# Root of a head norm during differential attention: eleven VectorE operations, or an addition and a power on GpSimd

**Profiler page.** One profiled execution on the slowest core, in us unless ns is written; L12 is line 12 of the kernel. 1 busy time (PEld: TensorE's weight loads), 2 busy tenths in 40 slices (PEclk: granted clock), 3 DMA queues, 4 the chain that ended last, 5 costly groups with the idle time before them and its releaser, 6 DMA issues.

```text
span 2277.1 us, 28476 instructions
## 1 busy us (share of the span) xinstructions
PE 2248.6 (99%) x11656; PEld 1827.9 (80%) x11663; DVE 1236.2 (54%) x1487; ACT 777.3 (34%) x1022; POOL 155.1 (7%) x109
## 2 busy tenths in 40 slices
PE   9999999999999999999998999999999999999999
PEld 7888888878888888887876788888876868888888
DVE  6434446597543355575567554354468864544443
ACT  4222234244422223353147322122334573212221
POOL 2000001030100000020000100000101201000000
PEclk9999999999999999999999999999999999999999
DMA  5223323210323222232320232322233201322322
GB/s 188 92 92 108 95 78 99 93 61 20 102 92 111 87 97 92 87 98 93 111 69 7 74 110 88 98 93 91 87 107 86 64 20 61 106 92 94 108 87 82
DMA packets 193299, 200.55 MB, mean 88 GB/s; under 512 B 6338, under 2 KB 187346, under 8 KB 193204
## 3 DMA queue, kind: packets, MB, share of 16 engines
q1 hardware_dynamic: 193204, 199.22, 27.5%
HBM read 191.93 MB, written 2.10 MB: 85 GB/s over the span
## 4 chain that ended last, share of the span: by engine, by line
PE 92%; DVE 5%; ACT 1%; issue 1%; DMA 0%; POOL 0%; DVEq 0%; ACTq 0%
PE psum L665 91%; DVE sm L2441 1%; PE psum L1146 0%; PE psum L1154 0%; DVE free_h L1922 0%; DVE w_lo L295 0%; DVE free_x L1919 0%; DVE rstd L1937 0%; DVE free_x L2567 0%; ACT free_h L1430 0%; DVE sm L2565 0%; DVE sm L2267 0%; ACT sq L1430 0%; DVE rs_hi L2041 0%; PE psum L897 0%
## 5 line engine op out<-in xcount | busy, mean ns | idle before, releaser
L665 PE MATMUL psum<-xg_lo,w_hi 128*128 128x512 f32 (+1 forms) x1576 | 608.4, 388 | 0.4 <-ACT free_x L1430 0.4
L665 PE MATMUL psum<-xg_hi,w_hi 128*128 128x512 f32 (+1 forms) x1528 | 595.8, 390 | 3.9 <-DVE xg_lo L1919 1.6
L665 PE MATMUL psum<-xg_hi,w_lo 128*128 128x512 f32 (+1 forms) x1528 | 592.9, 388 | 0.0
L287 ACT ACTIVATE w_hi<-w_raw 128x2048 fp32r<-128x2048 f32 (+1 forms) x178 | 338.7, 1903 | 479.2 <-PE psum L665 479.2
L295 DVE TENSOR_TENSOR w_lo<-w_raw,w_hi 128x2048 fp32r<-128x2048 f32 (+1 forms) x176 | 403.6, 2293 | 162.2 <-ACT w_hi L287 158.9
L665 PE MATMUL psum<-h_hi,w_hi 128*128 128x512 f32 x1144 | 451.5, 395 | 0.3 <-DVE h_lo L1919 0.3
L665 PE MATMUL psum<-h_hi,w_lo 128*128 128x512 f32 x1144 | 445.6, 390 | 0.0
L665 PE MATMUL psum<-h_lo,w_hi 128*128 128x512 f32 x1144 | 445.5, 389 | 0.0
L665 PEld LDWEIGHTS psum<-xg_lo,w_hi 128*128 128x128 f32 x1576 | 295.5, 188 | 62.7 <-ACT free_x L1430 1.4
L665 PEld LDWEIGHTS psum<-xg_hi,w_hi 128*128 128x128 f32 x1528 | 286.9, 188 | 67.6 <-issue 3.4
L665 PEld LDWEIGHTS psum<-xg_hi,w_lo 128*128 128x128 f32 x1528 | 286.9, 188 | 59.1
(11 more groups left out here) (303 smaller groups left out, 2101.6 us busy)
## 6 DMA issues: line engine op xcount, KB each, us to landing
w_raw<-in_mlp_w SPq DMA_DIRECT2D x64, 1024.0 KB, 5.3
w_raw<-in_ffn_w_gate SPq DMA_DIRECT2D x21, 1024.0 KB, 5.3
w_raw<-in_ffn_w_up SPq DMA_DIRECT2D x21, 1024.0 KB, 5.3
w_raw<-in_ffn_w_down SPq DMA_DIRECT2D x16, 1024.0 KB, 5.2
w_raw<-in_diff_w_in SPq DMA_DIRECT2D x12, 1024.0 KB, 5.1
w_raw<-in_w_in SPq DMA_DIRECT2D x9, 1024.0 KB, 5.2
w_raw<-in_dsa_w_in SPq DMA_DIRECT2D x9, 1024.0 KB, 5.2
w_raw<-in_ffn_w_down SPq DMA_DIRECT2D x8, 768.0 KB, 4.5
```

The costliest lines, as they stand in the source:

```text
L287: e.activation(w_hi[:, c % 2, 0:n], w_raw[:, c % 2, 0:n], ACT.Copy).then_inc(sem("hi_done"), 1)
L665: return pe.matmul(out, lhsT, rhs, start=start, stop=stop)
```

**Old kernel.**

- median of 3 runs: 2281.23 us (2280.76 to 2281.34)
- profiled execution: 2278.85 us, its span 2277.1 us
- TensorE matmul busy: 2248.6 us (99%)
- VectorE busy: 1236.2 us (54%)
- ScalarE busy: 777.3 us (34%)
- GpSimd busy: 155.1 us (7%), 109 instructions

**Task.**

```python
def rms_norm(x, g=None):
    y = xf * lax.rsqrt(jnp.mean(xf * xf, axis=-1, keepdims=True) + NORM_EPS)
    ...
def block(args):
    s = jnp.einsum('bqhcd,bkhcd->bhcqk', qb, k)
    p = jax.nn.softmax(jnp.where(mask, s, -jnp.inf), axis=-1)
    a = p[:, :, 0] - lam * p[:, :, 1]
    return jnp.einsum('bhqk,bkhe->bqhe', a, v)
o = rms_norm(o, subln_g) * (1.0 - lam_init)
return o.reshape(B, S, H * DIFF_V_DIM) @ w_out
```

**Patch.** The seed and the Newton steps leave VectorE's stream. GpSimd, which has nothing else between its multiplication for the last rotated keys and the squares of the next norm, waits for the copy of unit 21, adds the epsilon in place and raises the sum to the power -1/2 into `rs_sq`, with an exponent tile made by a memset. The consumer at unit 27 waits for the power.

```diff
+        minus_half = sb("minus_half", [P, 1])
...
-            def sua_seed():
-                dve.wait_ge(*use("a2", "_ptc", 22))
-                ts(sua_stat, sua_stat, eps_rest, None, ALU.add).then_inc(use("sua", "_rms")[0], 1)
-                dve.wait_ge(*use("sua", "_rms", 1))
-                link(ts(rs_sq[:].bitcast(I32), sua_stat.bitcast(I32), -0.5, 1597463007.0, ALU.mult, ALU.add))
-            def sua_newton():
-                t = buf_d[:, 1, 0:P]
-                link(tt(t, rs_sq[:], rs_sq[:], ALU.mult))
-                link(stt(t, t, -0.5, sua_stat, ALU.mult, ALU.mult))
-                link(stt(rs_sq[:], t, 1.5, rs_sq[:], ALU.add, ALU.mult))
...
-                if u == 23:
-                    sua_seed()
-                if u in (24, 25, 26):
-                    sua_newton()
                 if u == 27:
                     gn_rsqrt("sua")
...
             for r in range(4):
                 pack_cos(r)
+            pool.memset(minus_half[:], -0.5).then_inc(sem("minus_half"), 1)
+            pool.wait_ge(*use("a2", "_ptc", 22))
+            pool.tensor_scalar(sua_stat, sua_stat, eps_rest, None, ALU.add).then_inc(sem("sua_eps"), 1)
+            pool.wait_ge(sem("minus_half"), 1)
+            pool.wait_ge(sem("sua_eps"), 1)
+            pool.tensor_tensor(rs_sq[:], sua_stat, minus_half[:].to_broadcast([P, P]), ALU.pow).then_inc(use("sua", "_rms")[0], 1)
             fin(5)
```

**Outcome.** New time over old: 1.0035, so close to no change.

The changed kernel takes 2288.26 us in the median of 8 runs (2286.58 to 2292.74), the kernel before 2281.28 us beside it (8 runs): 7.0 us more, ratio 1.0035 with a 95% interval of 1.0026 to 1.0044, which is clear of noise. The profiled execution took 2286.58 us, its span 2284.8 us against 2277.1 us before. The forecast was 2278.7 us.

A forecast was written before the change was run, and what follows sets the result against it. VectorE was taken to set the pace in units 23 to 27; about 3.4 us removed, partly returned as waits for TensorE, counted as 2.5 us gained: 2281.23 less 2.5 gives 2278.7 us, range 2277.0 to 2289.0.

The forecast's parts named there:

- the price of the power: GpSimd's power of 128 elements a partition: no row shows it, so an open term; some 10 us left, 78 ns an element.
- the likeliest case: Whole kernel: 2281.23 less 2.5, 2278.7 us, if the power comes in time; within 0.2% had chance 0.60.
- The room: GpSimd from input ready at 1217.45 to VectorE wanting the root at about 1228.3: a power up to 10 us costs nothing.
- The gain: VectorE, units 23 to 27: eleven small operations removed, about 3.4 us, some returning as waits for TensorE; 2.5 us counted.
- the 1228.3 us that were forecast: When VectorE, with 3.4 us less to do, would want the root, instead of at 1231.71.
- The guess on the clock: Between 1228 and 1238 the granted clock was 0.84; a shorter stall may keep it higher; no separate size given.
- The other side that was named: Power takes some 20 us, VectorE stands 10 us at unit 27, TensorE starves; about 2289 us, about one in three.

**Why the prediction was wrong.**

**The main cause.** The one power operation of GpSimd on a 128x128 tile takes 20.75 us. Its input is ready at about 1217.6 us. VectorE wants its result at 1229.6 us, at unit 27, to split the root into a high and a low half, and stands in its order for 9.62 us, with the combinations and maxima of the next units behind it; TensorE gets nothing to do for 11.72 us. That is the loss: with a multiplication of the same operands in place of the power, and nothing else changed, the kernel took 2277.92 us (0.9992 of the kernel before beside it) against 2288.26 us with the power (1.0035), and VectorE found the result there when it came.

**The step that failed** is the price of the power. The prediction said that no row showed it, and let the likeliest case rest on its fitting into some 10 us, 78 ns an element of a partition, where a GpSimd addition takes 2.5 ns. That comparison bounds nothing: the power of 128 columns costs 162 ns an element, some 64 times that addition. With 64 of the 128 columns it took 10.56 us and with one column 0.56 us, so it is paid by the element, 159 ns for each beyond a fixed part of about 0.4 us, and not once at the first use.

**The room was right.** The prediction held that a power of up to 10 us costs nothing. With a power of only 64 of the 128 columns, which took 10.56 us, the result was there half a microsecond before VectorE came, and the kernel took 2277.85 us (ratio 0.9988, 0.9978 to 0.9997), as with the multiplication. The room, from the start of the power to VectorE's coming, was 11.07 us there.

**The gain was about right in size.** 2.5 us were counted for taking eleven operations, some 3.4 us, out of VectorE's stream. Take the stretch from VectorE's maximum of unit 24 to its first addition to the residual: with the multiplication it lasts 42.83 us, in the kernel before 45.41 us, 2.58 us more. The medians say 2.0 us (2277.92 against 2279.88 us, ratio 0.9992, 0.9983 to 1.0002), close to the edge of what the runs resolve. Of the 2.58 us, 2.34 us lie ahead of the split of the root (11.02 us from the start of the stretch with the multiplication, 13.36 us before). Most of what is missing to 3.4 us comes back as waits for TensorE, 0.26 and 0.61 us ahead of the maxima of units 27 and 28 in the traces after the change and with the multiplication; so VectorE came at 1229.6 us and not at the 1228.3 us that were forecast.

**The guess on the clock** was that a shorter stall may keep it higher. With the multiplication the granted clock was 1.00, the 2.4 GHz level, between 1228 and 1238 us, where it had been 0.84. But the stall in that stretch was no shorter: TensorE waited 1.99 us for the combination of unit 28, against 1.80 us before; what had gone were the waits of 0.81 and 0.50 us ahead of it, and one of 1.05 us had become 0.47 us. Which of them kept the clock up stays open. It was worth little: behind the split TensorE was busy for 1.40 us less (26.88 against 28.28 us), and that part of the stretch was 0.24 us shorter (31.81 against 32.05 us).

**The sum as measured.** In the stretch just named, VectorE's split of the root moves from 13.36 us behind the start in the kernel before (1218.35 to 1231.71) to 20.73 us in the kernel after (1218.48 to 1239.21), 7.37 us later: 2.25 us of work and order gained, 9.62 us of waiting lost. The stretch as a whole grows by 7.73 us, the medians by 7.0 us. Most of the other 0.36 us is the lower clock right behind the gap: TensorE's four transposes of unit 28 took 1.11 us there, 0.83 us at the same place before the change, where the clock fell too, and 0.66 us at the full clock.

**The other side that was named** was this one, with a power of some 20 us, a wait of 10 us, a fall of the clock and 2289 us. Its mechanism came out: 20.75 us, 9.62 us and 2288.26 us. That its 20 us came so close is luck, since no row gave it. The range, 2277.0 to 2289.0 us, held both sides, but this side had only one case in three; with no row for the one operation on which everything hung, it deserved at least as much weight as the case in which the power fits.

**Where the result is used counts.** With the power left at 20.75 us but its use moved from unit 27 behind unit 31, no maximum stands behind the wait, and the kernel took 2281.32 us (ratio 1.0004, 0.9995 to 1.0014): the loss goes, and no gain is left, since VectorE still waits 4.43 us there.

**What to carry to other kernels.**

Fewer instructions are not less time: eleven small VectorE operations, 3.4 us in all, did what an addition and a power of GpSimd took 0.61 and 20.75 us for. Moving work to an idle engine is worth the time that it frees on the busy one, as long as the result is there before the busy engine comes to its wait; compare the duration with that room, and where no row has the operation's price, give both outcomes equal weight or measure it on a tile of one column and of half the columns. If the result must come late, let its consumer stand where nothing else is queued behind the wait.

**What the runs showed of the hardware.**

- A power with a tensor as its exponent on GpSimd, here -1/2: 0.56 us for 128x1, 10.56 us for 128x64, 20.75 and 20.77 us for 128x128. Other exponents were not run. The addition of a scalar took 0.61 us and the multiplication of two operands 0.40 us on the same 128x128 tile. The Trainium skill (GPSIMD Engine Reference, section "Elementwise — side-by-side cycle accounting") gives about 2.6 cycles an element for operations of two inputs, which is an estimate of 2.2 ns at the 1.2 GHz that the page gives for the engine's clock. The additions of 128x512 here, 1.30 us or 2.5 ns an element, are near that, and the power is not.
- The long power did not visibly slow VectorE beside it. A maximum of 128x768, which reads PSUM, took 0.96 us with the power running and 0.96 us with the multiplication long done; a combination of 128x512 from two tiles of SBUF took 0.75 us with the power running (at 1221.97) and 0.75 us without it (at 1221.59 in the run with the multiplication).
- In the first 2 us after TensorE had stood 11.72 us, the granted clock was 0.50, the lower level of 1.2 GHz, and over the first 10 us (1242 to 1252) it was 0.84. In the run with a small power ahead of the large one, VectorE's wait was the same (9.64 us), but the granted clock was 0.72 over the first 10 us after TensorE's gap (1243.56 to 1253.56), and the stretch from the maximum of unit 24 to the first addition to the residual lasted 53.61 us (1220.04 to 1273.65) instead of 53.14 us. The same instructions took longer there: eight products with the values, from 1246.67 in the one and 1248.45 in the other, took 1.06 and 1.38 us. So the same wait cost about half a microsecond more by the clock.
- The clock fell without a long gap too: in the kernel before it was 0.50 between 1236 and 1238 us, after waits of 1.05, 0.81, 0.50 and 1.80 us.
